# Moving weight additions from GpSimd to VectorE, and reordering the gated FFN's steps, in a one-core backbone step

## The chip, the core and the metric

The kernel runs on one core of a Trainium2 chip. A core has five engines with a queue of instructions each: TensorE (PE in the profile) multiplies, VectorE (DVE) and ScalarE (ACT) work on SBUF and PSUM, GpSimd (POOL) works on SBUF and issues DMAs here, and SyncE (SP) issues most of the DMAs. They meet only through semaphores. The metric is the device time of one execution in microseconds; lower is better.

## What is computed

One layer of a diffusion backbone runs on 640 tokens (512 latent, 128 context), width 1024: a modulated RMSNorm, a mixer of two kinds of heads, then a modulated RMSNorm and a gated feed-forward network with a depthwise convolution of width 3. The change touches only the last:

```python
def _convffn(h, rows, l, p):
    up = jnp.einsum('bld,df->blf', h, p['ffn_w_up'][l])      # 1024 -> 2 x 2816
    up = _dwconv3(up, p['ffn_conv_w'][l], rows)              # three taps along the tokens
    gate, val = jnp.split(up, 2, axis=-1)
    return jnp.einsum('blf,fd->bld', jax.nn.silu(gate) * val, p['ffn_w_down'][l])
```

Everything is float32. The kernel gets its precision by splitting each operand into a rounded part and a rest (`x_hi`, `x_lo`) and adding three products.

## The kernel before

The feed-forward network is cut into 22 **pairs** t = 0 to 21, each with 128 gate channels and the 128 value channels that belong to them. `x` is (1024 x 640), and one pair's weights are two units of 128 x 1024. For pairs 0 to 2 (`PLAIN`) TensorE makes the four products of halves directly. From pair 3 on (`fast_pair`) it uses Winograd's form of Strassen's scheme: seven products P1, P6, P7, P2, P5, P4, P3 in this order, each of 12 matmuls, instead of eight, where sums of weights and sums of activations stand for some of the operands. Between P4 and P3 comes `down_step(t - 2)`, 15 matmuls with the finished activation of pair t - 2.

The other engines, for one pair:

- **Weights.** SP loads units into a ring `raw` of 5. Sums of weights go into `wsum`: a first sum of 128 x 1024 on VectorE (`weight_sums`, L1882, the instruction on L1887), then two of 128 x 512 on GpSimd (L884, instructions L888 and L890), each of which needs the one before. Each of four slots (0 to 3) of a pair is then rounded by ScalarE (`ffn_hi`, L1232, `w_hi`) and the rest taken by VectorE (`ffn_lo`, L1880, `w_lo`). Slot 1 needs the second sum, slot 2 the third; slot 3 holds also the down weights.
- **Product sums.** VectorE adds products from PSUM (`product_sum`, L1903): U2 and WW into `pieces`, C22, C21 and C12 into `xf`, the up projection. ScalarE copies P1 (`take_p1`, L1239) and the finished C11 (`take_c11`, L1245).
- **Convolution and gate.** ScalarE makes the middle tap of value (gv = 1) and gate (gv = 0) in three instructions (`middle_tap`, L1206 to L1208), VectorE the outer taps in two (`outer_pair`, L1860 and L1861). Then ScalarE's silu (`gate_silu`, L1213), VectorE's product with the value (`gated`, L1868), ScalarE's rounding (`round_act`, L1220) and VectorE's rest (`split_act`, L1873) follow one another. GpSimd's queue writes the activation to HBM (`acts`), for the second half of the down projection later.

The gate half of pair t - 1 is convolved while pair t is multiplied. The order on each engine is written by hand: `pair_step(t)` of ScalarE (L1247) and of VectorE (L1905). What a `link` call of VectorE adds is a wait behind each instruction until a semaphore shows as many increments as VectorE has made itself through `link` on that name; if another engine or another helper raised it too, that wait is met early. TensorE's order is that of `fast_pair` and is the same in both kernels. It may start P6 when the bank is freed by C21 of the pair before, P7 when C12 has freed its own, P2 when P1 has been copied, P5 when U2 is made, P4 when WW is made, P3 when C22 is made.

Of the kernel before, what the change touches and what calls it, by code (L numbers as in the profile page):

```python
# [39 lines left out]
HW = 512  # L40
# [96 lines left out]
def fast_before(t):  # L137

    return sum(f not in PLAIN for f in range(t))
# [246 lines left out]
def build(nc, io):  # L386
# [12 lines left out]
    with ctx:  # L399
# [325 lines left out]
        @block.sync  # L725
        def _(eng):
            def load(dst, src, name):
                eng.dma_start(dst, src).then_inc(sem(name), 16)

            def load_pair(dst, e, q, name):  # L730


                for what in range(2):
                    s, at = ada_pair(e, what, q)
                    src = io["slots"][s, :, at - at % UNIT:at - at % UNIT + UNIT].rearrange("p (k c) -> p k c", k=2)
                    load(dst.rearrange("p (k w c) -> p k w c", k=2, w=2)[:, :, what, :],
                         src[:, :, at % UNIT:at % UNIT + PAIR], name)

            def fetch(r0, r1):

                for r in range(r0, r1):
                    if r >= RING:
                        kind, *which = STREAM[r - RING]
                        if kind == "ada":
                            eng.wait_ge(sem("ada_used"), 2 * which[0] + which[1] // 2 + 1)
                        elif kind != "weight":
                            eng.wait_ge(sem("lo_ready"), raw_last(STREAM[r - RING]))
                            if kind == "up" and which[1] == 0 and which[0] not in PLAIN:
                                eng.wait_ge(sem("wsums"), 3 * fast_before(which[0]) + 3)
                        else:  # L750
                            eng.wait_ge(sem("hi_ready"), which[0] + 1)
                            eng.wait_ge(sem("lo_ready"), which[0] + 1)
                    kind, *which = STREAM[r]
                    if kind == "ada" and which[0] < ADA_EARLY:
                        load_pair(raw[:, r % RING, :], *which, f"raw_in{r % RING}")
                        continue
                    if kind in ("up", "down"):
                        s, half = ffn_source(kind, *which)
                    else:
                        s, half = ada_source(*which) if kind == "ada" else weight_source(*which)  # L760
                    load(raw[:, r % RING, :], io["slots"][s, :, half * UNIT:(half + 1) * UNIT], f"raw_in{r % RING}")

            load(feats[0:NEMB, :], io["feats"], "ld_filt")
            load(w1[0:NEMB, :], io["hy_w1"][0], "ld_filt")
            for rows in (slice(0, NHID), slice(NHID, P)):
                load(w3[rows, :], io["hy_w3"][0], "ld_w3")
            eng.wait_ge(sem("ld_hcol"), 32)
            fetch(0, 4)
            for i in range(NT):
                load(xin[:, i, :], x_rows(i), f"ld_x{i}")  # L770
            fetch(4, 5)
            for q in range(PIECES):
                load_pair(apart(q), APART, q, f"ld_apart{q}")
            def reload(f):

                eng.wait_ge(sem(f"spilled{f % 2}"), 16 * (f // 2 + 1))
                if f < 3:
                    eng.wait_ge(sem("lo_ready"), SPLIT[NF - 1, 2])
                elif f < AGAIN:
                    eng.wait_ge(sem("fconv"), 2 * (NF - 1 if f < 5 else NF))  # L780
                else:
                    eng.wait_ge(sem("b_split"), f - AGAIN + 1)
                load(again(f), acts[f], f"ld_a{f % AGAIN}")

            first_b = PLACE["down", 1, 0]
            fetch(5, first_b + 4)
            for f in range(AGAIN):
                reload(f)
            for m in range(4, PAIRS_DOWN):
                fetch(first_b + m, first_b + m + 1)  # L790
                for f in range(2 * m - 1, min(2 * m + 1, NF)):
                    reload(f)
            reload(NF - 1)
            stores = [(i, cols) for i in range(NT) for cols in y_parts(i)][:-1]
            for n, (i, cols) in enumerate(stores):
                if i < NT - 2:
                    eng.wait_ge(sem("y_ready"), n + 1)
                elif i == NT - 2:
                    eng.wait_ge(sem("y_scaled"), 1)
                else:  # L800
                    eng.wait_ge(sem("y_last"), 1)
                dst = io["y_sample"][0][i * P:(i + 1) * P, :] if i < TS // P else io["y_prompt"][0]
                load(dst.rearrange("t (n c) -> t n c", c=HW)[:, cols, :], x1[:, cols, i, :], "stored")
            eng.wait_ge(sem("stored"), 16 * (len(stores) + 1))
            eng.wait_ge(sem("state_stored"), 16 * HEADS)
# [3 lines left out]
        def _(eng):  # L809
# [71 lines left out]
                eng.dma_start(x1[:, n, NT - 1, :], io["x_prompt"][0][:, cols], accum_op=ALU.add).then_inc(sem("ld_res"), 16)  # L881
            eng.wait_ge(sem("zspec_ready"), 3)
            load(grow2[:, :, :], gates[1].partition_broadcast(P), "ld_gate2")
            def weight_sums(t):  # L884

                gate = arrived(eng, ("up", t, 0))
                eng.wait_ge(sem("wsums"), 3 * fast_before(t) + 1)
                nc.gpsimd.tensor_tensor(wsum[:, 0, :], wsum[:, 2, :], gate[:, 0:HW], ALU.add).then_inc(sem("wsums"), 1)  # L888
                eng.wait_ge(sem("wsums"), 3 * fast_before(t) + 2)
                nc.gpsimd.tensor_tensor(wsum[:, 3, :], wsum[:, 0, :], gate[:, HW:UNIT], ALU.add).then_inc(sem("wsums"), 1)  # L890

            for t in range(NF):
                if t + 2 < NF and t + 2 not in PLAIN:
                    weight_sums(t + 2)
                eng.wait_ge(sem("act_ready"), t + 1)
                load(acts[t], actf[:, t % 2, :], f"spilled{t % 2}")
            if len(PLAIN) < NF:
# [5 lines left out]
        def _(eng):  # L903
# [343 lines left out]
            def pair_step(t):  # L1247

                banks = [bank for bank, _ in UP_BANKS[t]]
                plain = t in PLAIN  # L1250
                ffn_hi(t, 3)
                ffn_hi(t, 2)
                if not plain:
                    take_p1(t)
                middle_tap(t - 1, 0)
                if plain:
                    take_half(half_count(t, 1), banks[0], t, 1, 0)
                gate_silu(t - 1)
                if plain:
                    take_half(half_count(t, 2), banks[1], t, 1, 1)  # L1260
                round_act(t - 1)
                ffn_hi(t + 1, 1)
                if plain:
                    middle_tap(t, 1)
                    take_half(half_count(t, 3), banks[2], t, 0, 0)
# [5 lines left out]
                    round_again(1)  # L1271
                elif t + 1 not in PLAIN:
                    ffn_hi(t + 1, 0)
                if plain:
                    take_half(half_count(t, 4), banks[0], t, 0, 1)
                else:
                    middle_tap(t, 1)

            def round_again(f):

# [51 lines left out]
            round_act(1)  # L1332
            ffn_hi(HEAD_PAIRS + 1, 0)
            middle_tap(HEAD_PAIRS, 1)
            take_half(half_count(HEAD_PAIRS, 4), first_banks[0], HEAD_PAIRS, 0, 1)
            for t in range(HEAD_PAIRS + 1, NF):
                pair_step(t)
# [37 lines left out]
        def _(eng):  # L1375
# [503 lines left out]
                slot_free(eng, t, slot)  # L1879
                link(V.tensor_tensor(split_target(w_lo, t, slot), src, split_target(w_hi, t, slot).bitcast(F32), ALU.subtract), "lo_ready")  # L1880

            def weight_sums(t):  # L1882

                arrived(eng, ("up", t, 0))
                arrived(eng, ("up", t, 1))
                r0, r1 = PLACE["up", t, 0] % RING, PLACE["up", t, 1] % RING
                link(V.tensor_tensor(ap(wsum, HW, [(HW, 2), (1, HW)]), ap(raw, r0 * UNIT, [((r1 - r0) * UNIT + HW, 2), (1, HW)]),  # L1887
                                     ap(raw, r1 * UNIT, [(0, 2), (1, HW)]), ALU.add), "wsums")

            def product_sum(t, which):  # L1890

# [13 lines left out]
            def pair_step(t):  # L1905

                fast, next_fast = t not in PLAIN, t + 1 < NF and t + 1 not in PLAIN
                if t - 1 not in PLAIN:
                    product_sum(t - 1, C12)
                ffn_lo(t, 3)  # L1910
                ffn_lo(t, 2)
                if fast:
                    product_sum(t, U2)
                outer_pair(t - 1, 0)
                if fast:
                    product_sum(t, WW)
                if next_fast:
                    weight_sums(t + 1)
                gated(t - 1)
                split_act(t - 1)  # L1920
                if fast:
                    product_sum(t, C22)
                    product_sum(t, C21)
                ffn_lo(t + 1, 1)
                if t + 1 == NF:
                    ffn_lo("B", 0)
                    split_again(0)
# [1 line left out]
                elif next_fast:  # L1929
                    ffn_lo(t + 1, 0)  # L1930
                outer_pair(t, 1)

            def split_again(f):

# [15 lines left out]
            split_t(2)  # L1950
            outer_pair(1, 1)
            outer_pair(1, 0)
            weight_sums(HEAD_PAIRS + 1)
            gated(1)
            ffn_lo(HEAD_PAIRS + 1, 1)
            ffn_lo(HEAD_PAIRS + 1, 0)
            split_act(1)
            split_t(3)
            outer_pair(HEAD_PAIRS, 1)
            for t in range(HEAD_PAIRS + 1, NF):  # L1960
                pair_step(t)

# [735 lines left out]
```

## Time and profile before

| | us |
|---|---|
| median of 3 runs | 915.22 |
| lowest and highest | 913.77, 917.59 |
| the profiled run | 917.59 |
| its span, first to last instruction | 915.8 |
| TensorE busy | 891.8 (97%) |
| VectorE busy | 691.7 (76%) |
| ScalarE busy | 441.1 (48%) |
| GpSimd busy | 104.4 (11%) |

The profile comes from one execution. The times of the whole kernel hide stages with different limits; the fast pairs run from about 527 to 827 us of the span, after them comes the second half of the down projection and the final norm. A timeline row gives the start, the duration, the engine, the line, what is written and read, and in brackets the idle time ahead of it and what ended it. Instructions of one engine overlap a little, so that the distance of two starts, not the duration, is what an instruction costs in a row of them.

### The profile page before, as it was taken

What the parts mean: (1) busy time and instruction counts of PE and PEld (TensorE: products, weight loads), DVE (VectorE), ACT (ScalarE), POOL (GpSimd) and SP (SyncE); (2) the same over time, 40 slices, a digit from 0 to 9 for tenths busy, and PEclk for the clock granted to TensorE, in tenths of its full rate; (3) what the DMA queues carried; (4) which work ended last, traced back from release to release, by engine and by line L of the source; (5) the groups of instructions that cost most, each with busy time, mean ns of one, the idle gap of its engine ahead of it and who ended that gap; (6) DMA issues with size and microseconds to landing.
All of it is one profiled execution on the core that took longest, in us unless ns stands there. A gap on an engine that the chain in (4) does not pass through costs nothing.

```text
span 915.8 us, 14075 instructions
## 1 busy us (share of the span) xinstructions
PE 891.8 (97%) x5374; PEld 791.3 (86%) x5374; DVE 691.7 (76%) x873; ACT 441.1 (48%) x710; POOL 104.4 (11%) x96
## 2 busy tenths in 40 slices
PE   7999999999999999999999999999999999999997
PEld 3469898898898898688779999999999999998885
DVE  5744765966966985699578898888888888888645
ACT  4835424334343323332265765656565655555343
POOL 2200000100000001002000113132221313110000
PEclk9999999999999999999799999999999999999999
DMA  8765243144134344225402232233323232345703
GB/s 286 252 201 187 75 134 137 34 159 144 63 122 145 97 157 144 81 69 118 136 17 76 74 119 95 87 120 121 107 75 130 103 101 101 130 150 194 269 0 116
DMA packets 39275, 112.76 MB, mean 123 GB/s; under 512 B 4471, under 2 KB 12663, under 8 KB 38568
## 3 DMA queue, kind: packets, MB, share of 16 engines
q1 hardware_dynamic: 33944, 93.58, 30.5%
q0 software_dynamic: 4800, 17.99, 6.4%
q8 instruction: 43, 0.70, 0.3%
q10 hardware_dynamic: 464, 0.30, 0.1%
q14 instruction: 24, 0.20, 0.1%
HBM read 101.48 MB, written 10.37 MB: 122 GB/s over the span
## 4 chain that ended last, share of the span: by engine, by line
PE 79%; DVE 13%; ACT 3%; issue 2%; DMA 2%; ACTq 0%; POOL 0%; DVEq 0%; POOLq 0%; SPq 0%
PE ps L2008 17%; PE ps L2009 17%; PE ps L2010 17%; PE ps L2508 14%; PE ps L2229 3%; PE ps L2028 2%; PE ps L2089 2%; DVE w_lo L1389 1%; PE ps L2241 1%; DMA part<-in_rates 1%; PE ps L2366 1%; DMA w<-in_hy_w 1%; PE ps L2036 1%; PE ps L2249 1%; ACT xn L1166 1%
## 5 line engine op out<-in xcount | busy, mean ns | idle before, releaser
L2008 PE MATMUL ps<-h_hi,w_hi 128*128 128x320 f32 x620 | 196.4, 317 | 2.4 <-DVE w_lo L1389 1.4
L2010 PE MATMUL ps<-h_hi,w_lo 128*128 128x320 f32 x620 | 191.6, 309 | 0.0
L2009 PE MATMUL ps<-h_lo,w_hi 128*128 128x320 f32 x620 | 191.5, 309 | 0.0
L2008 PEld LDWEIGHTS ps<-h_hi,w_hi 128*128 128x128 f32 x620 | 116.6, 188 | 3.9 <-issue 3.0
L2009 PEld LDWEIGHTS ps<-h_lo,w_hi 128*128 128x128 f32 x620 | 116.6, 188 | 0.0
L2010 PEld LDWEIGHTS ps<-h_hi,w_lo 128*128 128x128 f32 x620 | 116.4, 188 | 0.0
L1880 DVE TENSOR_TENSOR w_lo<-raw,w_hi 128x1024 fp32r<-128x1024 f32 (+1 forms) x53 | 64.2, 1212 | 18.6 <-ACT w_hi L1232 17.6
L1232 ACT ACTIVATE w_hi<-raw 128x1024 fp32r<-128x1024 f32 (+1 forms) x53 | 55.5, 1047 | 33.0 <-PE ps L2010 32.9
L1389 DVE TENSOR_TENSOR w_lo<-raw,w_hi 128x1024 fp32r<-128x1024 f32 x44 | 53.5, 1224 | 6.3 <-ACT w_hi L916 5.2
L888 POOL TENSOR_TENSOR wsum<-wsum,raw 128x512 f32<-128x512 f32 x19 | 33.1, 1743 | 220.1 <-DVE wsum L1887 220.1
L2008 PE MATMUL ps<-w_hi,h_hi 128*128 128x512 f32 x120 | 50.8, 423 | 2.0 <-DVE h_lo L1746 2.0
L1232 ACT ACTIVATE w_hi<-wsum 128x1024 fp32r<-128x1024 f32 x38 | 40.3, 1060 | 21.1 <-PE ps L2508 11.4
L1880 DVE TENSOR_TENSOR w_lo<-wsum,w_hi 128x1024 fp32r<-128x1024 f32 x38 | 46.4, 1221 | 3.1 <-ACT w_hi L1232 2.4
L2009 PE MATMUL ps<-w_lo,h_hi 128*128 128x512 f32 x120 | 48.4, 403 | 0.0
L2010 PE MATMUL ps<-w_hi,h_lo 128*128 128x512 f32 x120 | 48.3, 403 | 0.0
L916 ACT ACTIVATE w_hi<-raw 128x1024 fp32r<-128x1024 f32 x44 | 45.8, 1057 | 3.9 <-PE ps L2010 2.0
L2508 PE MATMUL ps<-t_hi,w_hi 128*128 128x320 f32 x152 | 47.0, 310 | 0.2 <-DVE pieces L1903 0.2
L2508 PE MATMUL ps<-h_hi,w_lo 128*128 128x320 f32 x152 | 47.0, 309 | 0.0
L2508 PE MATMUL ps<-t_hi,w_lo 128*128 128x320 f32 x152 | 47.0, 309 | 0.0
L2010 PE MATMUL ps<-t_hi,w_lo 128*128 128x320 f32 x152 | 47.0, 309 | 0.0
L2009 PE MATMUL ps<-t_lo,w_hi 128*128 128x320 f32 x152 | 47.0, 309 | 0.0
L2008 PE MATMUL ps<-t_hi,w_hi 128*128 128x320 f32 x152 | 47.0, 309 | 0.0
(320 smaller groups left out, 2134.1 us busy)
## 6 DMA issues: line engine op xcount, KB each, us to landing
raw<-in_slots SPq DMA_DIRECT2D x138, 512.0 KB, 4.8
acts<-actf POOLq DMA_DIRECT2D x22, 320.0 KB, 2.5
raw<-in_slots SPq DMA_DIRECT2D x24, 256.0 KB, 6.1
xf<-acts SPq DMA_DIRECT2D x12, 320.0 KB, 6.8
wsum<-acts SPq DMA_DIRECT2D x10, 320.0 KB, 7.8
xin<-in_x_sample SPq DMA_DIRECT2D x4, 512.0 KB, 11.9
grow<-gates POOLq DMA_DIRECT2D x2, 1024.0 KB, 11.7
x<-in_x_sample POOLq DMA_DIRECT2D x2, 1024.0 KB, 13.4
```

The costliest lines, as they stand in the source:

```text
L888: nc.gpsimd.tensor_tensor(wsum[:, 0, :], wsum[:, 2, :], gate[:, 0:HW], ALU.add).then_inc(sem("wsums"), 1)
L916: A(w_hi[:, n % SPLITS, :], src, ACT.Copy).then_inc(sem("hi_ready"), 1)
L1232: A(split_target(w_hi, t, slot), src, ACT.Copy).then_inc(sem("hi_ready"), 1)
L1389: V.tensor_tensor(w_lo[:, n % SPLITS, :], raw[:, r % RING, :], w_hi[:, n % SPLITS, :].bitcast(F32), ALU.subtract).then_inc(sem("lo_ready"), 1)
L1880: link(V.tensor_tensor(split_target(w_lo, t, slot), src, split_target(w_hi, t, slot).bitcast(F32), ALU.subtract), "lo_ready")
L2008: mm(out, lhs[0], rhs[0], start=first, stop=False)
L2009: mm(out, lhs[0], rhs[1], start=False, stop=False)
L2010: return mm(out, lhs[1], rhs[0], start=False, stop=last)
L2028: last = mm(ps[g * GROUP:(g + 1) * GROUP, bank, :], silu_c[:, GROUPS * j + g, :], piece[:, g % 2 * HW:(g % 2 + 1) * HW], start=(j == 0), s ...
L2089: last = mm(ps[:, 4 + 2 * cs + e, :], ktab[:, cs, e, k, m * P:(m + 1) * P], filt[:, cs, 2 * e + k, :], start=(k == 0), stop=(k == 1))
L2229: last = mm(chunk(h, j, c), kc[:, l % 2, c * P:(c + 1) * P], ap(QQ, c * P, [(2 * s, P // (2 * s)), (T + s, 2), (1, s)]), start=True, stop= ...
L2508: done = mm(ps[:, bank, 0:HT], w[i], r[j], start=False, stop=(k == NC - 1 and i == 1), skip_group_check=True)
```

## The change

Three things are changed, none of them in TensorE's program.

1. GpSimd's two additions for a pair's weights (19 pairs) go to VectorE, as parts 1 and 2 of `weight_sums(t, which)`; part 0 is VectorE's sum of before. Parts 0 and 1 stand ahead of `split_act`, part 2 behind C22. SP's wait for the third sum goes with them.
2. Slot 3 of pair t + 1 is split at the end of `pair_step(t)` instead of at the start of `pair_step(t + 1)`, on both engines.
3. On VectorE, `outer_pair(t - 1, 0)` stands ahead of U2, `gated(t - 1)` ahead of WW and the weight sums, and C21 behind the split of slot 1. On ScalarE, `take_p1(t)` stands behind the middle tap of pair t - 1.

```diff
@@ SyncE, the ring of weights
                             eng.wait_ge(sem("lo_ready"), raw_last(STREAM[r - RING]))
-                            if kind == "up" and which[1] == 0 and which[0] not in PLAIN:
-                                eng.wait_ge(sem("wsums"), 3 * fast_before(which[0]) + 3)
@@ GpSimd
-            def weight_sums(t):
-
-                gate = arrived(eng, ("up", t, 0))
-                eng.wait_ge(sem("wsums"), 3 * fast_before(t) + 1)
-                nc.gpsimd.tensor_tensor(wsum[:, 0, :], wsum[:, 2, :], gate[:, 0:HW], ALU.add).then_inc(sem("wsums"), 1)
-                eng.wait_ge(sem("wsums"), 3 * fast_before(t) + 2)
-                nc.gpsimd.tensor_tensor(wsum[:, 3, :], wsum[:, 0, :], gate[:, HW:UNIT], ALU.add).then_inc(sem("wsums"), 1)
-
             for t in range(NF):
-                if t + 2 < NF and t + 2 not in PLAIN:
-                    weight_sums(t + 2)
                 eng.wait_ge(sem("act_ready"), t + 1)
@@ ScalarE, pair_step(t)
-                ffn_hi(t, 3)
                 ffn_hi(t, 2)
-                if not plain:
-                    take_p1(t)
                 middle_tap(t - 1, 0)
                 if plain:
                     take_half(half_count(t, 1), banks[0], t, 1, 0)
+                else:
+                    take_p1(t)
                 gate_silu(t - 1)
...
+                if not plain:
+                    middle_tap(t, 1)
+                if t + 1 < NF:
+                    ffn_hi(t + 1, 3)
                 if plain:
                     take_half(half_count(t, 4), banks[0], t, 0, 1)
-                else:
-                    middle_tap(t, 1)
@@ VectorE, weight_sums(t, which), two new cases
+                elif which == 1:
+                    link(V.tensor_tensor(wsum[:, 0, :], wsum[:, 2, :], gate[:, 0:HW], ALU.add), "wsums")
+                else:
+                    link(V.tensor_tensor(wsum[:, 3, :], wsum[:, 0, :], gate[:, HW:UNIT], ALU.add), "wsums")
@@ VectorE, pair_step(t)
-                ffn_lo(t, 3)
                 ffn_lo(t, 2)
+                outer_pair(t - 1, 0)
                 if fast:
                     product_sum(t, U2)
-                outer_pair(t - 1, 0)
+                gated(t - 1)
                 if fast:
                     product_sum(t, WW)
                 if next_fast:
-                    weight_sums(t + 1)
-                gated(t - 1)
+                    weight_sums(t + 1, 0)
+                    weight_sums(t + 1, 1)
                 split_act(t - 1)
                 if fast:
                     product_sum(t, C22)
+                if next_fast:
+                    weight_sums(t + 1, 2)
+                ffn_lo(t + 1, 1)
+                if fast:
                     product_sum(t, C21)
-                ffn_lo(t + 1, 1)
...
                 outer_pair(t, 1)
+                if t + 1 < NF:
+                    ffn_lo(t + 1, 3)
```

The same split of slot 3 and the same two additions are put into the hand-written part ahead of `pair_step(3)`.

VectorE before, in a steady pair, from the split of slot 3 on: the names are those of the tiles, `pieces` the sums U2 and WW, `cf` the taps, `actf` the gate product.

```order
L1880 TENSOR_TENSOR w_lo<-raw,w_hi 128x1024 [waits hi_ready,raw_in2,down_step,raw_in0,summed]
L1880 TENSOR_TENSOR w_lo<-wsum,w_hi 128x1024 [waits hi_ready,prod_made,wsums,lo_ready]
L1903 TENSOR_TENSOR pieces<-ps,pieces 128x320 [waits p1_taken,prod_made,lo_ready]
L1860 SCALAR_TENSOR_TENSOR cf<-xf,vec,cf 128x10x63 [waits middle_tap,summed]
L1861 SCALAR_TENSOR_TENSOR cf<-xf,vec,cf 128x10x63 [waits dve_own]
L1903 TENSOR_TENSOR pieces<-ps,pieces 128x320 [waits p1_taken,prod_made,fconv]
L1887 TENSOR_TENSOR wsum<-raw 128x1024 [waits raw_in4,raw_in3,summed]
L1868 TENSOR_TENSOR actf<-cf 128x640 [waits spilled0,silu_done,wsums]
L1873 TENSOR_TENSOR a_lo<-actf,a_hi 128x640 [waits ahi_ready,act_ready]
L1903 TENSOR_TENSOR xf<-pieces,ps 128x320 [waits p1_taken,prod_made,a_ready]
L1903 TENSOR_TENSOR xf<-ps,pieces 128x320 [waits p1_taken,prod_made,summed]
L1880 TENSOR_TENSOR w_lo<-wsum,w_hi 128x1024 [waits hi_ready,prod_made,wsums,summed]
```

VectorE in the changed kernel, in the same pair, from the split of slot 2 on (the split of slot 3 and C12 now stand ahead of it):

```order
L1873 TENSOR_TENSOR w_lo<-wsum,w_hi 128x1024 [waits hi_ready,prod_made,wsums,summed]
L1853 SCALAR_TENSOR_TENSOR cf<-xf,vec,cf 128x10x63 [waits middle_tap,lo_ready]
L1854 SCALAR_TENSOR_TENSOR cf<-xf,vec,cf 128x10x63 [waits dve_own]
L1900 TENSOR_TENSOR pieces<-ps,pieces 128x320 [waits p1_taken,prod_made,fconv]
L1861 TENSOR_TENSOR actf<-cf 128x640 [waits spilled0,silu_done,summed]
L1900 TENSOR_TENSOR pieces<-ps,pieces 128x320 [waits p1_taken,prod_made,act_ready]
L1880 TENSOR_TENSOR wsum<-raw 128x1024 [waits raw_in4,raw_in3,summed]
L1883 TENSOR_TENSOR wsum<-wsum,raw 128x512 [waits raw_in4,raw_in3,wsums]
L1866 TENSOR_TENSOR a_lo<-actf,a_hi 128x640 [waits ahi_ready,wsums]
L1900 TENSOR_TENSOR xf<-pieces,ps 128x320 [waits p1_taken,prod_made,a_ready]
L1885 TENSOR_TENSOR wsum<-wsum,raw 128x512 [waits raw_in4,raw_in3,summed]
L1873 TENSOR_TENSOR w_lo<-wsum,w_hi 128x1024 [waits hi_ready,prod_made,wsums]
```

The outer taps (`cf`) now stand right behind one split and ahead of U2, and `actf` stands behind U2 with nothing else between; the two additions from GpSimd are the two rows of 128x512.

ScalarE before, from the rounding of slot 3 at the border of two pairs:

```order
L1232 ACTIVATE w_hi<-raw 128x1024 [waits down_step,raw_in4,raw_in0]
L1232 ACTIVATE w_hi<-wsum 128x1024 [waits prod_made,wsums]
L1239 ACTIVATE pieces<-ps 128x320 [waits summed,prod_made]
L1206 ACTIVATE cf<-xf,vec 128x640 [waits act_ready,summed,c11_taken]
L1207 ACTIVATE cf<-xf,cf,vec 128x1 [waits act_own]
L1208 ACTIVATE cf<-xf,cf,vec 128x1
L1213 ACTIVATE cf<-cf 128x640 [waits fconv]
L1220 ACTIVATE a_hi<-actf 128x640 [waits down_step,act_ready]
```

ScalarE in the changed kernel:

```order
L1220 ACTIVATE w_hi<-raw 128x1024 [waits down_step,raw_in2,raw_in0]
L1220 ACTIVATE w_hi<-wsum 128x1024 [waits prod_made,wsums]
L1194 ACTIVATE cf<-xf,vec 128x640 [waits act_ready,summed,c11_taken]
L1195 ACTIVATE cf<-xf,cf,vec 128x1 [waits act_own]
L1196 ACTIVATE cf<-xf,cf,vec 128x1
L1227 ACTIVATE pieces<-ps 128x320 [waits summed,prod_made]
L1201 ACTIVATE cf<-cf 128x640 [waits fconv]
```

The copy of P1 (`pieces`) changed places with the middle tap (`cf<-xf`), which waits for C12 (`summed`); the rounding of slot 3 is in the same place of the row, now as the last of the pair before.

## Rows read from the trace of the kernel before

**Rows 1.** Windows: length, busy us (count) by engine, granted clock, DMA share, GB/s.

```profile
435.00:445.00 10.00, 7.94 (x44) 6.68 (x45) 8.63 (x15) 3.40 (x9) 0.00 (x0) 0.98 1.07 305
445.00:455.00 10.00, 10.00 (x30) 8.22 (x30) 2.88 (x4) 1.74 (x4) 0.00 (x0) 0.51 0.02 6
544.12:811.70 267.58, 267.58 (x1683) 257.23 (x1684) 231.04 (x274) 155.75 (x239) 68.20 (x51) 1.00 0.31 104
```

**Rows 2.** Timeline, TensorE: start us, us; first and second product of a pair.

```profile
591.34 0.31 PE L2008 MATMUL ps<-h_hi,w_hi 128*128 128x320 f32 x1
...
593.10 0.31 PE L2008 MATMUL ps<-t_hi,w_hi 128*128 128x320 f32 x1
```

**Rows 3.** Timeline, VectorE, one steady pair; in brackets idle before it and releaser.

```profile
591.60 0.49 DVE L1903 TENSOR_TENSOR xf<-ps,pieces 128x320 f32<-128x320 f32 x1 [0.41 <-PE ps L2508]
592.12 1.22 DVE L1880 TENSOR_TENSOR w_lo<-raw,w_hi 128x1024 fp32r<-128x1024 f32 x1
593.26 1.22 DVE L1880 TENSOR_TENSOR w_lo<-wsum,w_hi 128x1024 fp32r<-128x1024 f32 x1
595.12 0.49 DVE L1903 TENSOR_TENSOR pieces<-ps,pieces 128x320 f32<-128x320 f32 x1 [0.64 <-PE ps L2010]
595.64 0.87 DVE L1860 SCALAR_TENSOR_TENSOR cf<-xf,vec,cf 128x630 f32<-128x630 f32 x1
...
597.46 0.49 DVE L1903 TENSOR_TENSOR pieces<-ps,pieces 128x320 f32<-128x320 f32 x1
597.99 1.22 DVE L1887 TENSOR_TENSOR wsum<-raw 128x1024 f32<-128x1024 f32 x1
599.13 0.82 DVE L1868 TENSOR_TENSOR actf<-cf 128x640 f32<-128x640 f32 x1
600.83 0.97 DVE L1873 TENSOR_TENSOR a_lo<-actf,a_hi 128x640 fp32r<-128x640 f32 x1 [0.88 <-ACT a_hi L1220]
...
607.34 0.49 DVE L1903 TENSOR_TENSOR xf<-ps,pieces 128x320 f32<-128x320 f32 x1 [0.41 <-PE ps L2508]
```

**Rows 4.** The page's costliest groups: GpSimd's first addition, busy us, mean ns.

```profile
L888 POOL TENSOR_TENSOR wsum<-wsum,raw 128x512 f32<-128x512 f32 x19 | 33.1, 1743 | 220.1 <-DVE wsum L1887 220.1
```

**Rows 5.** Groups of VectorE by form: an addition of 128x512 within SBUF.

```profile
L1820 DVE TENSOR_TENSOR x<-x,cf 128x512 f32<-128x512 f32 x10 | 6.9, 692 | 0.3
```

**Rows 6.** Timeline, VectorE, ahead of the first fast pair and in it.

```profile
520.13 1.23 DVE L1887 TENSOR_TENSOR wsum<-raw 128x1024 f32<-128x1024 f32 x1
521.39 0.82 DVE L1868 TENSOR_TENSOR actf<-cf 128x640 f32<-128x640 f32 x1
524.66 1.22 DVE L1880 TENSOR_TENSOR w_lo<-wsum,w_hi 128x1024 fp32r<-128x1024 f32 x1 [2.44 <-ACT w_hi L1232]
...
533.85 0.48 DVE L1903 TENSOR_TENSOR pieces<-ps,pieces 128x320 f32<-128x320 f32 x1
...
536.19 0.49 DVE L1903 TENSOR_TENSOR pieces<-ps,pieces 128x320 f32<-128x320 f32 x1
```

**Rows 7.** Timeline, VectorE, last fast pair, where GpSimd adds nothing.

```profile
815.48 0.49 DVE L1903 TENSOR_TENSOR pieces<-ps,pieces 128x320 f32<-128x320 f32 x1 [0.64 <-PE ps L2010]
...
818.65 0.82 DVE L1868 TENSOR_TENSOR actf<-cf 128x640 f32<-128x640 f32 x1 [0.34 <-ACT cf L1213]
820.35 0.83 DVE L1873 TENSOR_TENSOR a_lo<-actf,a_hi 128x640 fp32r<-128x640 f32 x1 [0.87 <-ACT a_hi L1220]
```

**Rows 8.** Timeline, ScalarE, the steady pair: middle tap and silu.

```profile
593.63 0.82 ACT L1206 ACTIVATE cf<-xf,vec 128x640 f32<-128x640 f32 x1
...
594.79 0.37 ACT L1208 ACTIVATE cf<-xf,cf,vec 128x1 f32<-128x1 f32 x1
597.46 0.74 ACT L1213 ACTIVATE cf<-cf 128x640 f32<-128x640 f32 x1 [2.31 <-DVE cf L1861]
```

**Rows 9.** Timeline, ScalarE, last fast pair: its silu.

```profile
817.82 0.74 ACT L1213 ACTIVATE cf<-cf 128x640 f32<-128x640 f32 x1 [2.30 <-DVE cf L1861]
```

**Rows 10.** Timeline, TensorE, first fast pair: its wait for a VectorE sum.

```profile
536.83 0.38 PE L2508 MATMUL ps<-t_hi,w_hi 128*128 128x320 f32 x1 [0.23 <-DVE pieces L1903]
```

More of the change, by code:

```diff
@@ L1261, in pair_step @@
                 round_act(t - 1)
-                ffn_hi(t + 1, 1)
+                if t + 1 < NF:
+                    ffn_hi(t + 1, 1)
+                else:
+                    ffn_hi(NF, 1)
                 if plain:
@@ L1334, in _ @@
             middle_tap(HEAD_PAIRS, 1)
+            ffn_hi(HEAD_PAIRS + 1, 3)
             take_half(half_count(HEAD_PAIRS, 4), first_banks[0], HEAD_PAIRS, 0, 1)
@@ L1880, in ffn_lo, with weight_sums @@
                 link(V.tensor_tensor(split_target(w_lo, t, slot), src, split_target(w_hi, t, slot).bitcast(F32), ALU.subtract), "lo_ready")
[L1882 to L1888, printed above, removed]
+            def weight_sums(t, which):
+                gate, value = arrived(eng, ("up", t, 0)), arrived(eng, ("up", t, 1))
+                if which == 0:
+                    r0, r1 = PLACE["up", t, 0] % RING, PLACE["up", t, 1] % RING
+                    link(V.tensor_tensor(ap(wsum, HW, [(HW, 2), (1, HW)]), ap(raw, r0 * UNIT, [((r1 - r0) * UNIT + HW, 2), (1, HW)]),
+                                         ap(raw, r1 * UNIT, [(0, 2), (1, HW)]), ALU.add), "wsums")
+                elif which == 1:
+                    link(V.tensor_tensor(wsum[:, 0, :], wsum[:, 2, :], gate[:, 0:HW], ALU.add), "wsums")
+                else:
+                    link(V.tensor_tensor(wsum[:, 3, :], wsum[:, 0, :], gate[:, HW:UNIT], ALU.add), "wsums")
             def product_sum(t, which):
@@ L1931, in pair_step @@
                 outer_pair(t, 1)
+                if t + 1 < NF:
+                    ffn_lo(t + 1, 3)
             def split_again(f):
@@ L1952, in _ @@
             outer_pair(1, 0)
-            weight_sums(HEAD_PAIRS + 1)
+            weight_sums(HEAD_PAIRS + 1, 0)
+            weight_sums(HEAD_PAIRS + 1, 1)
             gated(1)
@@ L1957, in _ @@
             split_act(1)
+            weight_sums(HEAD_PAIRS + 1, 2)
             split_t(3)
             outer_pair(HEAD_PAIRS, 1)
+            ffn_lo(HEAD_PAIRS + 1, 3)
             for t in range(HEAD_PAIRS + 1, NF):
```

## The prediction, made before the changed kernel had run

> **What bounds the kernel now.** I read the windows of the feed-forward stage first. From 544.12 to 811.70 us TensorE is busy for all of 267.58 us, at a granted clock of 1.00 [rows 1]. A busy TensorE proves little, since its ends are modelled, so I took starts: the first product of a pair starts at 591.34 and the second at 593.10, so a product of twelve matmuls takes 1.76 us [rows 2]. Seven products make 12.3 us and the down step the other 3.4 of the pair's 15.74 (below). In this stage TensorE waits for nobody, and nothing that is done on other engines can shorten a pair: a gain has no place to come from. What has to be read is how near the others are to becoming the limit.
>
> VectorE's timeline of one pair answers that [rows 3]. It starts the pair with C12 at 591.60, 0.26 us after TensorE's new pair began, and the next at 607.34, 15.74 us later. Three times in between it stands: 0.41 us for the last product, 0.64 for P6 and 0.88 for the rounded activation, 1.93 us in all. So its own list takes 13.81 us of 15.74. The second number to see is that each of these stands waits for the TensorE or ScalarE with something else already done: VectorE is in step with TensorE and arrives early.
>
> **The change, part by part.**
>
> *The two additions.* GpSimd's additions take 1.74 us each, 19 of them from the first line [rows 4]. They leave GpSimd, on which nothing but the spill is then left, and go to VectorE. A 128x512 addition from SBUF to SBUF takes 0.69 us there [rows 5], and with the 0.03 us to the next linked instruction 0.72; two are 1.44 us for each pair.
>
> *The first sum.* In the steady pair it goes from 597.99 to the next start at 599.13, 1.14 us [rows 3]. VectorE's wait behind it counts only its own additions to `wsums`, while GpSimd raises that semaphore too, so that the wait is already met. Only the very first one, when nobody had raised it, shows the full wait: 520.13 to 521.39, 1.26 us [rows 6]. With all three sums on VectorE the count is exact and every one waits as the first did. I take 1.26; the low end is 1.14.
>
> *The length of the VectorE list.* From starts in [rows 3]: five product sums at 0.52 us, 2.62; four weight splits at 1.14, 4.56; two pairs of outer taps at 1.82 (595.64 to 597.46), 3.64; the gate product 0.82 and 0.03, 0.85. The activation split `a_lo` is 0.97 us here but 0.83 in the last fast pair, where GpSimd adds nothing [rows 7], and GpSimd adds nothing in the new kernel: 0.86 with its step to the next, and 1.00 as the high end. Then the sums, 1.26 and 1.44. Together 15.23 us, 0.51 below a TensorE pair. By work alone VectorE would just keep up.
>
> *The moves.* The order before never let VectorE wait for ScalarE's middle tap: between C12 and the outer taps stood two splits and a wait for P6, between C21 and the outer taps two splits. In the new order one split stands in each place. The middle tap needs the sum: 0.49 us for the sum, 0.03 to ScalarE, 1.53 for the three instructions (593.63 to 594.79 and 0.37) [rows 8], and 0.09 back, 2.14 us from the start of the sum. The 0.09 is from the silu of the last pair, which starts at 817.82 and takes 0.74 [rows 9], and the gate product starts at 818.65 [rows 7]; the 0.03 is the step from the taps' end to the silu. VectorE has 0.52 and 1.14 to do meanwhile, and stands 0.48 us, twice a pair. Bounds: 0, if ScalarE is early by something that I do not see, and 0.6 with a slower hand-over.
>
> The gate product now comes right behind U2. The silu starts when the taps end (597.46 in [rows 8], where VectorE goes on with WW at 597.46 too) and hands over 0.83 us later; U2 hides 0.52, so VectorE stands 0.31. The last pair shows this very stand, where no weight sum lies between: 0.34 us [rows 7]. The old wait of 0.88 us for `a_hi` is gone, as WW and two sums (2.5 us) lie over it.
>
> *The sum per pair.* All three stands follow from VectorE's own last instruction through ScalarE and back, so being late does not shorten them: 15.23 + 0.48 + 0.48 + 0.31 = **16.50 us**. That is a closed loop, 0.76 above TensorE's 15.74. The waits for TensorE do vanish, since VectorE comes late to each. TensorE then waits for VectorE, at P7 (bank freed by C12), P2 (P1 copied, which waits for C12), and P5 (U2).
>
> *The entry.* Until 520.13 nothing differs. Before, VectorE then stood 2.44 us for a weight whose sum GpSimd made [rows 6], and reached U2 of the first fast pair at 533.85. Now it has two additions (1.44) more ahead of U2 and, by the new order, a pair of taps (1.82), but stands less: the sum is there at 522.1, ScalarE's rounding at 523.2, the first split runs from 523.4 and the second from 524.96, its rounding having waited its turn. Behind that come 1.14 for it, `a_lo` 0.86, a sum 0.72, a split of t 1.52, taps 1.82, two splits 2.28, taps 1.82: U2 starts at 535.1, 1.26 later. In the kernel before, TensorE already waited for VectorE in that pair, until 536.83 [rows 10], 0.15 after the end of WW, which started at 536.19 and took 0.49 [rows 6], so the first pair loses from the start.
>
> *The end.* From U2 of pair 3 to U2 of pair 21 are 18 loops: 535.1 + 18 x 16.50 = 832.1. Its end and the 0.15 to TensorE give 832.75 for P5. Before, U2 of pair 21 started at 815.48, 0.26 after P6 [rows 7]; P7 and P2 come between, so P5 started 3.26 later, at 818.74. TensorE is **14.0 us** late. Pair 21 prepares no sums for a pair 22, so VectorE's list there is 2.7 us of sums shorter, and from there on TensorE has long down products to do and was never kept waiting: the lag stays, and nothing adds to it.
>
> *At no price.* SP's wait for `wsums` goes; weights that come earlier help no one, as no row of VectorE's pair waits for a transfer [rows 3], and the wait for `lo_ready` that is left comes at least 13 us ahead of the use. Slot 3's split is moved over a pair's border; ScalarE's rounding for it follows the down step, and TensorE needs it only for P4, more than 6 us behind. The spill's queue is only freer. ScalarE does as much as before and is busy 155.75 of 267.58 us in the stage [rows 1].
>
> **Skill against trace.** Where GpSimd's additions ran, `a_lo` took 0.97 us and without them 0.83, but the gate product at 599.13, which lay under a GpSimd addition as well, took the same 0.82 as at 818.65, where there was none [rows 3, 7]. The Trainium skill, SBUF — State Buffer, section "SBUF: two separate sides", says that GpSimd and VectorE lock their shared pair of ports against each other, an operation with two SBUF inputs on VectorE included, and that the loser waits for the whole instruction. By that rule as much as GpSimd's 3.5 us a pair could be given back; by the rows it is 0.14.
>
> **Rivals.** *VectorE stays in step.* If the three stands together are under 0.51 us a pair and not 1.27, VectorE ends its list within 15.74 and TensorE never waits: 915 us, or a microsecond less in the first pair. That is the case that is not slower, and the price at which it turns is exact. For it speaks that work alone fits; against it, that the silu's stand was seen at 0.34 and that the middle tap alone is 1.53 us behind a 1.14 us split. Chance 0.06.
>
> *The ports give back more.* GpSimd's additions overlap gate product, `a_lo`, C22, C21 and the start of a split. If these were lengthened by 0.76 us in sum, the loop fits again, and the time is 915. It is the rule of the skill's page above. Their rows show 0.14, in one instruction. Chance 0.04.
>
> *The clock falls.* TensorE now has three or four gaps of 0.1 to 0.4 us a pair. Once it ran 10 us at 0.51, from 445 to 455 us, that is at 1.2 instead of 2.4 GHz, after it had been busy for only 7.94 of the 10 us before [rows 1]. One such period costs some 5 us; one or more of them give 934 and up. Against it: it was a single time, and in the new loop TensorE would be busy 15.74 of 16.50 us. Chance 0.05.
>
> *Faster.* Only the 0.4 us at 536.83 could be won, so no chance above 0.01 for over 0.5%.
>
> **The numbers.** The profiled run took 917.59 us, 1.8 around its span of 915.8; with 14.0 it would be 931.6. The median of the three runs is 915.22, 2.4 below it, and I forecast that: 915.2 + 14.0 = **929.2 us**, with chance 0.84 for a loop bound by VectorE. Bounds of the terms, times 18: the first sum at 1.14 takes off 2.1; `a_lo` at 1.00 adds 2.5; hand-overs of 0.2 instead of 0.09 add 0.33 a pair, 5.9, and stands half as long take off 11. I take the first with half of the last, and the second with half of the third: **921 to 935**. Slower by over 0.5% (4.6 us, about what a measurement of this kernel can tell from no change): 0.84 and 0.05, 0.89. Within 0.5%: both rivals that stay in step, 0.10. Faster 0.01.
>
> **What the profile of the changed kernel would show.** C12 starts 16.5 us apart; VectorE waits for ScalarE three times a pair, 0.48, 0.31 and 0.48, and for TensorE not at all; the first sum goes on after 1.26 and the others after 0.72; `a_lo` is 0.83; TensorE waits for `xf`, `pieces` and U2. If C12 stays 15.74 apart, the stands were wrong. If the distance is right and the time is not, the end or the clock was.

## The result, and the profile after

Measured beside each other, the kernel before has a median of 914.5 us in 4 runs (912.5 to 917.59) and the changed kernel 930.25 us in 4 (927.26 to 931.35): a ratio of 1.0164, with a 95% interval of 1.0126 to 1.0203. The change makes the kernel slower, by 15.75 us between the medians. The profiled run took 929.31 us, its span is 927.5.

The windows of the stage, in the columns of [rows 1]:

```profile
540.00:820.00 280.00, 277.15 (x1675) 255.51 (x1674) 251.97 (x305) 152.71 (x238) 9.20 (x17) 1.00 0.29 100
```

TensorE is no longer busy all the time, at a granted clock of 1.00: it is busy for 277.15 of 280 us, where it was for 267.58 of 267.58. The busy column even hides most of it, since a modelled end reaches into the gap behind it; the starts, further down, show it whole. VectorE's busy share rose from 86% to 90%, and not to 100%. The timeline of VectorE for one steady pair, from C12 to the next C12, shows both its instructions and where it stands; it answers to [rows 3]:

```profile
610.20 0.48 DVE L1900 TENSOR_TENSOR xf<-ps,pieces 128x320 f32<-128x320 f32 x1
610.72 1.22 DVE L1873 TENSOR_TENSOR w_lo<-wsum,w_hi 128x1024 fp32r<-128x1024 f32 x1
612.40 0.88 DVE L1853 SCALAR_TENSOR_TENSOR cf<-xf,vec,cf 128x630 f32<-128x630 f32 x1 [0.46 <-ACT cf L1196]
613.31 0.88 DVE L1854 SCALAR_TENSOR_TENSOR cf<-xf,vec,cf 128x630 f32<-128x630 f32 x1
614.22 0.49 DVE L1900 TENSOR_TENSOR pieces<-ps,pieces 128x320 f32<-128x320 f32 x1
615.05 0.82 DVE L1861 TENSOR_TENSOR actf<-cf 128x640 f32<-128x640 f32 x1 [0.33 <-ACT cf L1201]
615.91 0.49 DVE L1900 TENSOR_TENSOR pieces<-ps,pieces 128x320 f32<-128x320 f32 x1
616.43 1.23 DVE L1880 TENSOR_TENSOR wsum<-raw 128x1024 f32<-128x1024 f32 x1
617.69 0.69 DVE L1883 TENSOR_TENSOR wsum<-wsum,raw 128x512 f32<-128x512 f32 x1
618.42 0.82 DVE L1866 TENSOR_TENSOR a_lo<-actf,a_hi 128x640 fp32r<-128x640 f32 x1
619.28 0.49 DVE L1900 TENSOR_TENSOR xf<-pieces,ps 128x320 f32<-128x320 f32 x1
619.80 0.69 DVE L1885 TENSOR_TENSOR wsum<-wsum,raw 128x512 f32<-128x512 f32 x1
620.53 1.22 DVE L1873 TENSOR_TENSOR w_lo<-wsum,w_hi 128x1024 fp32r<-128x1024 f32 x1
621.67 0.48 DVE L1900 TENSOR_TENSOR xf<-ps,pieces 128x320 f32<-128x320 f32 x1
622.19 1.23 DVE L1873 TENSOR_TENSOR w_lo<-raw,w_hi 128x1024 fp32r<-128x1024 f32 x1
623.82 0.88 DVE L1853 SCALAR_TENSOR_TENSOR cf<-xf,vec,cf 128x630 f32<-128x630 f32 x1 [0.41 <-ACT cf L1196]
624.73 0.88 DVE L1854 SCALAR_TENSOR_TENSOR cf<-xf,vec,cf 128x630 f32<-128x630 f32 x1
625.64 1.22 DVE L1873 TENSOR_TENSOR w_lo<-raw,w_hi 128x1024 fp32r<-128x1024 f32 x1
626.78 0.48 DVE L1900 TENSOR_TENSOR xf<-ps,pieces 128x320 f32<-128x320 f32 x1
```

C12 starts at 610.20 and at 626.78, 16.58 us apart; before it was 15.74. In brackets are three stands, 0.46, 0.33 and 0.41 us, all three released by ScalarE (the middle tap of the gate half, the silu, the middle tap of the value half), and none by TensorE. The first sum runs from 616.43 to the next start at 617.69, 1.26 us, and both additions of 128x512 take 0.69 and 0.73 to the next start. `a_lo` is 0.82 us.

VectorE's waits over the stage, summed (us in total, times, longest), say the same for all pairs:

```profile
DVE cf L1853 <- ACT cf L1196: 15.2, 35, 0.5
DVE actf L1861 <- ACT cf L1201: 5.7, 17, 0.3
```

The loads of weights into TensorE wait at three places of a pair: for C12 (`xf`) ahead of P7, for the copy of P1 (`pieces` from ScalarE) ahead of P2, and ahead of P5, where the profile names no releaser (`issue`):

```profile
PEld ps L2013 <- DVE xf L1900: 4.5, 17, 0.3
PEld ps L2513 <- ACT pieces L1227: 3.1, 18, 0.2
PEld ps L2513 <- issue: 6.8, 17, 0.4
```

In one pair these are 0.27, 0.18 and 0.40 us, together 0.85, and the pair is 0.84 longer than before. What P5 waits for is named by its first matmul, U2:

```profile
614.86 0.38 PE L2513 MATMUL ps<-t_hi,w_hi 128*128 128x320 f32 x1 [0.16 <-DVE pieces L1900]
...
631.44 0.39 PE L2513 MATMUL ps<-t_hi,w_hi 128*128 128x320 f32 x1 [0.17 <-DVE pieces L1900]
```

The entry and the exit of the stage are these, in VectorE's timeline, answering to [rows 6] and [rows 7]:

```profile
516.33 1.23 DVE L1880 TENSOR_TENSOR wsum<-raw 128x1024 f32<-128x1024 f32 x1
517.59 0.69 DVE L1883 TENSOR_TENSOR wsum<-wsum,raw 128x512 f32<-128x512 f32 x1
...
531.31 0.49 DVE L1900 TENSOR_TENSOR pieces<-ps,pieces 128x320 f32<-128x320 f32 x1
```

```profile
829.77 0.49 DVE L1900 TENSOR_TENSOR pieces<-ps,pieces 128x320 f32<-128x320 f32 x1
830.60 0.82 DVE L1861 TENSOR_TENSOR actf<-cf 128x640 f32<-128x640 f32 x1 [0.34 <-ACT cf L1201]
...
832.30 0.83 DVE L1866 TENSOR_TENSOR a_lo<-actf,a_hi 128x640 fp32r<-128x640 f32 x1 [0.35 <-ACT a_hi L1208]
```

From the first sum to U2 of the first fast pair are 14.98 us, where they were 13.72. From that U2 to the one of the last pair are 298.46 us, 18 times 16.58. TensorE's P5 of the last pair starts at 830.41:

```profile
830.41 0.39 PE L2513 MATMUL ps<-t_hi,w_hi 128*128 128x320 f32 x1 [0.16 <-DVE pieces L1900]
```

Behind it come 97.1 us to the end of the span. Before, with P5 at 818.74 and the end at 915.8, they were also 97.1: the lag is carried to the end unchanged. Counted from the first sum, P5 came 298.6 us later before and 314.1 now, so **15.5 us** were lost in the fast pairs. The two profiled spans differ by less, 11.7 us, because all of the stage lies 3.8 us earlier. Ahead of it TensorE was at the lower clock (1.2 GHz of 2.4) for 3.4 us, between 443 and 447 us, where before it was for 10.2, between 444 and 455 us:

```profile
435.00:445.00 10.00, 8.04 (x43) 6.64 (x43) 8.12 (x15) 2.87 (x8) 0.00 (x0) 0.93 1.02 294
445.00:455.00 10.00, 10.00 (x46) 8.35 (x46) 4.22 (x6) 1.75 (x4) 0.00 (x0) 0.90 0.01 2
```

In both traces the lower clock began at the end of the window from 435 to 445 us, in which TensorE was busy for 8.04 us here and for 7.94 before [rows 1]. The 6.8 us less at half the clock account for up to 3.4 of the 3.8 (an estimate); the rest is open. That lies ahead of everything that the change touches, and the medians, 15.75 apart, agree with the stage.

### The profile page after: what moved, and what is told of

Same layout as the page of the kernel before. It is cut to its first block and busy times, and to the rows that moved or that the text cites. A ratio compares the mean times of both kernels' runs of the same rounds, so it can differ in the third digit from the quotient of the medians.

```text
span 927.5 us, 14075 instructions
## 1 busy us (share of the span) xinstructions
PE 901.0 (97%) x5374; PEld 789.2 (85%) x5374; DVE 719.1 (78%) x911; ACT 439.7 (47%) x710; POOL 38.8 (4%) x58
## 5 line engine op out<-in xcount | busy, mean ns | idle before, releaser
L2013 PE MATMUL ps<-h_hi,w_hi 128*128 128x320 f32 x620 | 196.2, 317 | 2.1 <-DVE w_lo L1382 1.4
L2015 PE MATMUL ps<-h_hi,w_lo 128*128 128x320 f32 x620 | 191.6, 309 | 0.0
L1194 ACT ACTIVATE cf<-xf,vec 128x640 f32<-128x640 f32 x44 | 36.5, 831 | 57.6 <-issue 31.8
L2513 PE MATMUL ps<-t_hi,w_hi 128*128 128x320 f32 x152 | 48.4, 318 | 4.3 <-DVE pieces L1900 4.3
L1853 DVE SCALAR_TENSOR_TENSOR cf<-xf,vec,cf 128x630 f32<-128x630 f32 x44 | 38.5, 875 | 15.9 <-ACT cf L1196 15.6
L2013 PE MATMUL ps<-t_hi,w_hi 128*128 128x320 f32 x152 | 48.8, 321 | 0.1
L2513 PE MATMUL ps<-h_hi,w_hi 128*128 128x320 f32 x152 | 48.7, 320 | 0.0
L2513 PE MATMUL ps<-t_hi,w_lo 128*128 128x320 f32 x152 | 47.0, 309 | 0.0
```

The lines of the kernel that those rows point to most:

```text
L1194: link(A(out, x, ACT.Copy, scale=taps[1]))
L1853: link(V.scalar_tensor_tensor(out=right, in0=ap(xf, at, rows), scalar=taps[0], in1=right, op0=ALU.mult, op1=ALU.add))
L2013: mm(out, lhs[0], rhs[0], start=first, stop=False)
L2015: return mm(out, lhs[1], rhs[0], start=False, stop=last)
L2513: done = mm(ps[:, bank, 0:HT], w[i], r[j], start=False, stop=(k == NC - 1 and i == 1), skip_group_check=True)
```

## The experiments

The theory: VectorE's list and its stands for ScalarE form a closed loop, which is longer than TensorE's pair. The rivals: VectorE's added work is the whole loss, whatever the order; a stand that is removed comes back as another; VectorE and GpSimd block each other. The measure beside the time is the distance of two starts of `a_lo` from one pair to the next, constant to 0.02 us over the steady pairs, except in the two kernels that fall into step with TensorE (taps_covered, all_covered).

| kernel | us a pair | median | median before, beside it | ratio (95%) |
|---|---|---|---|---|
| before | 15.74 | | 914.5 | |
| changed | 16.58 | 930.25 | 914.5 | 1.0164 (1.0126 to 1.0203) |
| adds_only | 16.08 | 920.1 | 913.24 | 1.0064 (1.0044 to 1.0085) |
| order_only | 16.89 | 935.86 | 913.24 | 1.0225 (1.0200 to 1.0249) |
| taps_covered | 15.54, then 15.74, one 16.09 | 914.33 | 913.24 | 1.0009 (0.9988 to 1.0030) |
| gate_covered | 16.40 | 927.26 | 913.24 | 1.0130 (1.0100 to 1.0161) |
| one_more_add | 17.30 | 944.55 | 915.43 | 1.0313 (1.0290 to 1.0335) |
| gpsimd_beside | 17.80 | 952.95 | 915.43 | 1.0404 (1.0378 to 1.0429) |
| all_covered | 15.35, then 15.74 | 915.24 | 915.43 | 0.9998 (0.9982 to 1.0014) |
| gpsimd_copies | 16.83 | 934.81 | 913.47 | 1.0233 (1.0207 to 1.0258) |
| gpsimd_memset | 16.58 | 930.09 | 913.47 | 1.0177 (1.0158 to 1.0196) |
| sum_wait_covered | 16.46 | 927.35 | 913.47 | 1.0140 (1.0118 to 1.0162) |

The times come from four series, each with the kernel before beside it, whose median went from 913.24 to 915.43 us; the changed kernel is in the first only. So kernels of different series are compared by how far each is over the kernel before of its own; the changed kernel is 15.75 us over.

**The additions alone.** VectorE's `pair_step` of before, with the sums in three parts:

```diff
                 if next_fast:
-                    weight_sums(t + 1)
+                    weight_sums(t + 1, 0)
+                    weight_sums(t + 1, 1)
                 gated(t - 1)
                 split_act(t - 1)
                 if fast:
                     product_sum(t, C22)
+                if next_fast:
+                    weight_sums(t + 1, 2)
```

> The kernel before with one part of the change: GpSimd's two additions run on VectorE; the moved steps stand as before, with the third sum behind C22. Theory of the closed loop: VectorE's list is 15.23 us a pair and has one stand on ScalarE, the wait for a_hi, because the gate product now comes behind the first two sums and nothing covers silu's product, rounding and hand-over: 0.84 us. 16.05 to 16.1 us a pair, 18 pairs, so 6 to 7 us over the kernel before, 921. Rival, that the added work on VectorE is the whole loss and the order is not: 16.5 us a pair, 929 as in the changed kernel.

Measured: 16.08 us a pair and 6.9 us over the kernel before. The one stand left is where it was said to be:

```profile
DVE a_lo L1861 <- ACT a_hi L1208: 14.0, 16, 0.9
```

The added work alone costs less than half of the loss.

**The order alone.** The changed kernel with the additions given back to GpSimd:

```diff
                 if next_fast:
-                    weight_sums(t + 1, 0)
-                    weight_sums(t + 1, 1)
+                    weight_sums(t + 1)
...
-                if next_fast:
-                    weight_sums(t + 1, 2)
```

> The changed kernel with its additions back on GpSimd; only the order is changed. Rival of the added work: VectorE's list is shorter than TensorE's pair, so 915. Theory of the closed loop: the same three stands on middle tap and silu (1.2 us) and a fourth, for the split of slot 1, since GpSimd's addition (1.81 us) and ScalarE's rounding come behind the first sum and less work lies between than before: about 1.8 us. 16.75 us a pair, so 18 us over the kernel before, 933, slower than with the additions on VectorE.

Measured: 16.89 us a pair, 22.6 us over the kernel before. With less work on VectorE it is slower than the changed kernel. VectorE's waits hold the two kinds of stand of the changed kernel and a fourth stand, 1.93 us a pair:

```profile
DVE w_lo L1885 <- ACT w_hi L1232: 28.9, 15, 1.9
DVE cf L1865 <- ACT cf L1208: 13.0, 30, 0.5
DVE actf L1873 <- ACT cf L1213: 5.0, 15, 0.3
```

It is 0.14 us a pair more than expected. So the order costs more than the additions, and within this order the move of the additions to VectorE saved 0.31 us a pair. The rival, that the added work is the whole loss whatever the order, is refuted.

**The taps covered again.** In the changed kernel VectorE's two splits go back to where they hid the middle taps (the first also in the hand-written part):

```diff
                     product_sum(t - 1, C12)
+                ffn_lo(t, 3)
                 ffn_lo(t, 2)
...
-                ffn_lo(t + 1, 1)
                 if fast:
                     product_sum(t, C21)
+                ffn_lo(t + 1, 1)
...
                 outer_pair(t, 1)
-                if t + 1 < NF:
-                    ffn_lo(t + 1, 3)
```

> The changed kernel, on VectorE with the split of slot 3 back between C12 and the outer taps and the split of slot 1 back behind C21; gate product and the two additions on VectorE stay as changed, ScalarE's order stays. Closed loop: both stands on the middle tap (0.46 and 0.41 us in the changed kernel) are covered, the stand on the silu (0.34) stays: 15.37 + 0.34 is under or just at TensorE's 15.74, so TensorE sets the pair again, 15.7 to 15.8 us, 915 to 917. Rival, that VectorE's work is too much whatever its order: stays above 16.2 us a pair, 924 or more.

Measured: no difference from the kernel before that could be told (1.0009). All three additions are on VectorE, and its pairs come 15.54 us apart until it has made up its late start, then 15.74 with TensorE. Two instructions of a pair, moved, undo the whole loss.

**The silu covered.**

```diff
-                gated(t - 1)
                 if fast:
                     product_sum(t, WW)
                 if next_fast:
                     weight_sums(t + 1, 0)
+                gated(t - 1)
+                if next_fast:
                     weight_sums(t + 1, 1)
```

> The changed kernel with VectorE's gate product moved behind WW and the first sum, so that the silu is covered; the rest as changed. Closed loop: the 0.34 us stand on the silu goes, a small one of 0.1 for a_hi comes, 16.3 to 16.4 us a pair instead of 16.58, 4 us less in all, 926. Rival, that a stand which goes is replaced by a wait for something else of the same length: 16.58 us, 930.

Measured: 16.40 us a pair, 0.18 less, and 14.0 us over the kernel before instead of 15.75. By starts, `a_lo` comes 0.84 us behind the second addition and not 0.72 or 0.73, so some 0.12 of the 0.31 us came back as a stand for `a_hi`, which follows from the gate product; the two stands on the middle taps remain.

**One addition more, and the wait behind the first sum.** Two kernels. In one_more_add, shown here, the third sum is made twice. In sum_wait_covered the first sum goes ahead of WW, and the wait for its completion, which `link` put right behind it, goes to the second sum, behind WW:

```diff
+                    link(V.tensor_tensor(wsum[:, 3, :], wsum[:, 0, :], gate[:, HW:UNIT], ALU.add))
                     link(V.tensor_tensor(wsum[:, 3, :], wsum[:, 0, :], gate[:, HW:UNIT], ALU.add), "wsums")
```

> The changed kernel with its third sum made twice on VectorE, one addition of 128x512 more in each fast pair; the result is the same. Closed loop bound by VectorE: 0.72 us more a pair, 17.3 us instead of 16.58, and 13 us more in all, 943. Rival, that VectorE is only near the bound and part of the addition hides in its stands for ScalarE: between 16.6 and 17.2 us a pair, 932 to 940.

> The changed kernel with VectorE's first weight sum moved ahead of WW and its completion waited for only by the second sum, so that WW lies over it. The term tested is the first sum's price, 1.26 us with its wait against 1.14 without: 16.46 us a pair instead of 16.58, 2 us less in all, 928. If the wait had no part in the price: 16.58, 930.

Measured: 17.30 us a pair for the first, 0.72 more, and 29.1 us over the kernel before; 16.46 for the second, 0.12 less, and 13.9 us over. The added instruction hides in none of the stands, and the first sum's completion wait is a real part of its price.

**GpSimd beside VectorE.** In the changed kernel GpSimd gets two idle instructions a pair, released by the first sum as its additions were:

```diff
+            def beside(t):
+                eng.wait_ge(sem("wsums"), 3 * fast_before(t) + 1)
+                for k in range(2):
+                    eng.wait_ge(sem("size_added"), NT - 2 + 2 * fast_before(t) + k)
+                    nc.gpsimd.tensor_tensor(spare[:, :], x1[:, 0, k, 0:464], x1[:, 1, k, 0:464], ALU.add).then_inc(sem("size_added"), 1)
```

> The changed kernel, with two idle additions of 128x464 on GpSimd in each fast pair, released by the first sum as GpSimd's were before; nobody uses their result (they read the residual x1 and write a spare tile). Rival of the shared ports: VectorE's instructions are locked out while GpSimd's run, up to 3 us a pair, so the pair goes well over 17.5 us and the time over 945. By the rows of before: a_lo goes from 0.83 to 0.97 us or stays, and nothing else: 16.6 to 16.75 us a pair, 930 to 933.

> The changed kernel with two idle copies of 128x464 on GpSimd in each fast pair (one SBUF input each, from x1 to a spare tile), at the place of the idle additions before. If GpSimd holds the ports that VectorE's second SBUF input needs whenever it reads SBUF, a_lo and the third sum are longer than 0.83 and 0.69 us, as with the additions (1.70 and 1.05), by no more than GpSimd's shorter run: 17.0 to 17.8 us a pair, 937 to 952. If only GpSimd's two-input operations do it: 16.58 us, 930.

> The same with two idle fills of 128x464 on GpSimd, which read nothing. If the hold is for reading: a_lo 0.83, 16.58 us a pair, 930. If GpSimd's writing alone blocks VectorE as well: a_lo over 0.9 and over 16.7 us a pair, 933 or more.

Measured: 17.80 us a pair with additions, 16.83 with copies, 16.58 with fills. My forecast for the additions, 16.6 to 16.75, missed, and the rival's hit. That for the copies missed too: they cost more than nothing and less than the 17.0 to 17.8 us expected, and the third sum was not held. In VectorE's timeline beside the additions two instructions are longer than in the changed kernel:

```profile
609.51 0.69 DVE L1893 TENSOR_TENSOR wsum<-wsum,raw 128x512 f32<-128x512 f32 x1
610.24 1.70 DVE L1876 TENSOR_TENSOR a_lo<-actf,a_hi 128x640 fp32r<-128x640 f32 x1
611.97 0.49 DVE L1910 TENSOR_TENSOR xf<-pieces,ps 128x320 f32<-128x320 f32 x1
612.49 1.05 DVE L1895 TENSOR_TENSOR wsum<-wsum,raw 128x512 f32<-128x512 f32 x1
```

`a_lo` takes 1.70 instead of 0.82 us, the third sum 1.05 instead of 0.69; C22 at 611.97, with one input in PSUM, keeps its 0.49. Together that is 1.24 us, and the pair is 1.22 longer. Beside copies only `a_lo` is longer:

```profile
619.39 1.07 DVE L1876 TENSOR_TENSOR a_lo<-actf,a_hi 128x640 fp32r<-128x640 f32 x1
...
621.02 0.69 DVE L1895 TENSOR_TENSOR wsum<-wsum,raw 128x512 f32<-128x512 f32 x1
```

GpSimd's side of the same pairs, the two additions and the two copies:

```profile
609.57 3.42 POOL L888 TENSOR_TENSOR spare<-x 128x464 f32<-128x464 f32 x2 [13.88 <-DVE wsum L1890]
618.69 2.21 POOL L888 COPY spare<-x 128x464 f32<-128x464 f32 x2 [14.14 <-DVE wsum L1890]
```

Seen one by one, the additions end at 611.25 and 612.99. Take 0.82 and 0.69 us of work off the ends of `a_lo` and of the third sum, and they were let go at 611.12 and 612.85, 0.13 and 0.14 us ahead of those ends. The first copy ends at 619.79 and `a_lo` was let go at 619.64, 0.15 ahead; the second copy ends at 620.90, before the third sum is due. So VectorE's instruction is held for what is left of the GpSimd instruction under way, and copies cost less because they are shorter. The same holds in the kernel before: `a_lo` starts at 600.83 in [rows 3] with the first addition ending at 601.11, and takes 0.97. In gpsimd_memset the fills end at 604.49, with `a_lo` begun at 604.16 at its full speed of 0.82 us.

So GpSimd instructions that read SBUF hold back VectorE instructions with two inputs in SBUF, and GpSimd instructions that only write do not, as far as fills of 0.49 us can show it. It goes the other way too. These are GpSimd's own additions, of the kernel order_only, where VectorE stands still beside the second one, and below them the second one of the kernel before, beside `a_lo`:

```profile
L888 POOL TENSOR_TENSOR wsum<-wsum,raw 128x512 f32<-128x512 f32 x19 | 33.0, 1735 | 250.8 <-DVE wsum L1892 250.8
L890 POOL TENSOR_TENSOR wsum<-wsum,raw 128x512 f32<-128x512 f32 x19 | 24.6, 1296 | 1.5
...
L890 POOL TENSOR_TENSOR wsum<-wsum,raw 128x512 f32<-128x512 f32 x19 | 33.2, 1749 | 1.5
```

The second is 1.30 us there, and 1.75 in the kernel before. Two engines can thus hold each other where no semaphore stands between them.

**Everything covered.** The taps and the silu covered, all additions on VectorE:

> The kernel with the covered taps, and the gate product moved behind the first sum as well, so that no stand is left but those for TensorE; all additions on VectorE. Closed loop: VectorE's list of 15.2 to 15.3 us fits into TensorE's 15.74 in every pair, and TensorE is the bound: 913 to 915, no difference from the kernel before, since TensorE has no idle time in the stage that could be won. If it beats the kernel before by more than 0.3%, something other than TensorE's list was on the path before.

Measured: a ratio of 0.9998, no difference from before, and TensorE busy for all of the 276 us from 544 to 820. With TensorE busy throughout, an order of VectorE has nothing more to win in this stretch, in the kernel before either.

## Why the prediction was right, and where it was not

It forecast 929.2 us on a median of 915.2; measured are 930.25 on 914.5.

- *The list and the price of the first sum.* The additions cost 0.72 each and the first sum 1.26 as taken; one_more_add and sum_wait_covered show both to 0.01 us.
- *The stands.* Forecast 0.48, 0.31, 0.48; by starts, C12 to the taps took 2.20 us (forecast 2.14), C21 to the taps 2.15 (2.14), the taps to the gate product 2.65 (2.65). The profile's brackets (0.46, 0.33, 0.41) are measured from an instruction's end, not from the next start, and so do not add up with the starts.
- *The loop.* 16.58 against 16.50. Of the 0.08 missing, 0.06 lies between C12 and the taps, nearly all of it in the hand-over from C12 to ScalarE, 0.08 us instead of 0.03. The middle tap of the gate half waits for one semaphore more, `c11_taken`, than that of the value half, whose hand-over was 0.04; that this is the reason is not shown. The rest is rounding. Times 18 the 0.08 is 1.4 us, and the stage lost 15.5 instead of the 14.0 forecast.
- *Entry and exit.* The entry was forecast at 15.0 us to U2 and took 14.98. At the exit the lag was carried unchanged.
- *Where TensorE waits.* For C12, the copy of P1 and U2, as forecast.
- *The ports: a wrong reading.* I took it that the gate product, at 0.82 us under a GpSimd addition, spoke against a lock. It does not: VectorE had started first, and GpSimd was the one held, which [rows 4] showed as 1.74 us for an addition that takes 1.30 when it is not held. The price for VectorE in this kernel, 0.14 us for `a_lo`, was right, because the order of before put GpSimd's reads under VectorE's PSUM sums; the reason given for it was not, and gpsimd_beside shows that such additions (128x464) at another place cost VectorE 1.24 us a pair. The Trainium skill (SBUF — State Buffer, "SBUF: two separate sides") states the lock, for VectorE operations with two SBUF inputs against GpSimd operations that read SBUF; the fills, which read nothing and cost nothing, agree, and so does a hold that lasts until the GpSimd instruction under way is nearly done.
- *What did not happen.* VectorE in step, more given back by the ports, and a lower clock within the stage: 15.74 was not reached, `a_lo` fell by 0.14 alone, and the stage's clock is 1.00.

## What to carry to other kernels

An engine that is 97% busy by its own work need not keep up: add to its list the round trips through other engines that it starts itself and waits for, with the work that lies over each, and compare that loop with the period of the engine that bounds. When work is moved onto an engine near its limit, the place of each instruction over such a round trip can decide more than the work; here two splits in another place were worth the whole loss. And before calling two engines free of contention, look at both sides: the one whose duration did not grow may have been the one that got there first.

## What was not expected of the hardware

GpSimd's idle additions cost the kernel some 22 us without anybody using them (37.5 us over the kernel before instead of 15.75), more than the change under study. And single spans carry a few us that have nothing to do with the edit: in the traces of these twelve kernels TensorE is granted the lower clock (1.2 GHz instead of 2.4) once between 435 and 455 us, ahead of the stage, for 3.4, 6.8 or 10.2 us. The trace of gpsimd_beside has it also from 535.5 to 538.9 us, in the first fast pair, behind 5 us of which TensorE was busy for 3.27; no other has it within the stage. Of two single spans, differences below 5 us are therefore read with care, and the distance of pairs is the better measure.
